# Two transformer blocks on one core: the order of splits, loads and bank reads in a seven-product down projection

## What was changed

On SyncE the raw load of unit 3 is issued ahead of that of unit 2. On ScalarE and VectorE the splits for ring entry 1, and the weight sums of unit 3, are made behind the gate unit before the last one; unit 2's weight split goes ahead of its ring split, and entry 4 is split before the loop. The last low part of the differences (`diff_low`) becomes a step of its own. In the loop on VectorE the ring split moves behind the reads of finished banks; at q = 14 the bank reads also come ahead of the next weight sums. Weight sums of units 14 to 16 wait only for the kept sums that they read. A table load of ScalarE moves to q = 15.

```diff
-                for q in range(LAST_UNITS):
+                for q in (0, 1, 3, 2, *range(4, LAST_UNITS)):
                     if q < 2:
                         slot_free((U_LAST + q) % 2, (U_LAST + q) // 2)
...
                     gate_up(u % 2, u // 2, GATE_UNITS - 2 + j, j)
-                    ring_high(j)
+                    if j == 0:
+                        ring_high(0)
+                        ring_high(1)
+                last_split(2)
+                ring_high(2)
                 diff_high(HC - 1)
-                act.preload_act_table_set("natural_log_exp_and_others")
-                ring_high(2)
                 ring_high(3)
-                for q in range(2, LAST_UNITS):
+                ring_high(4)
+                for q in range(Q_PAIR, LAST_UNITS):
                     last_split(q)
                     if q + 2 < RINGS:
                         ring_high(q + 2)
+                    if q == Q_P7 + 1:
+                        act.preload_act_table_set("natural_log_exp_and_others")
...
-                    if q == Q_P7:
-                        dve.wait_ge(t_kept, kept_count(Q_P7 - 1))
+                    if q < Q_P4:
+                        dve.wait_ge(t_kept, kept_count(Q_PAIR + (HC + js.stop - 1) // 2))
...
+                def diff_low(i):
                     dve.wait_ge(h_hi_ready, i + (2 * FC + 1))
...
                     gate_up(u % 2, u // 2, GATE_UNITS - 2 + j, j, HC - 1, False)
-                    ring_low(j)
+                    if j == 0:
+                        ring_low(0)
+                        ring_low(1)
+                        weight_sums(Q_PAIR)
+                last_low(2)
                 ring_low(2)
+                diff_low(HC - 1)
                 ring_low(3)
-                for q in range(2, LAST_UNITS):
-                    if Q_PAIR <= q + 1 < LAST_UNITS:
+                ring_low(4)
+                for q in range(Q_PAIR, LAST_UNITS):
+                    if q + 1 < LAST_UNITS and q != Q_P7:
                         weight_sums(q + 1)
                     last_low(q)
-                    if q + 2 < RINGS:
-                        ring_low(q + 2)
                     if q == Q_MIXED + 1:
                         dve.wait_ge(p_copied, 2)
                         for t in range(2):
...
                             dve.tensor_tensor(out_tok[:, t, T:D], bank[6 + t][:, :], out_tok[:, 2 + t, T:D], ALU.add).then_inc(c_steps, 1)
+                        weight_sums(q + 1)
+                    if q + 2 < RINGS:
+                        ring_low(q + 2)
                     if q == Q_P7 + 1:
```

More of the change, by code:

```diff
@@ L2121, in last_steps @@
                     gate_up((b + j) % 2, (b + j) // 2, j, j, 0, True)
+                diff_low(0)
                 with dve.Fori(1, GATE_UNITS // 2 - 1) as i:
@@ L2124, in last_steps @@
                         gate_up((b + j) % 2, i + (b + j) // 2, 2 * i + j, j, i, False)
+                    diff_low(i)
                 for j in range(2):
```

## The program it belongs to

```python
h = rms_norm_2(x, norm_ffn_pre_g[l])
f = (jax.nn.silu(h @ w_gate[l]) * (h @ w_up[l])) @ w_down[l]   # 512x2816 @ 2816x1024
x = x + rms_norm_2(f, norm_ffn_post_g[l])
```

## Where the time went without the edit

| what | value |
|---|---|
| median of three runs | 1868.54 us |
| profiled execution, its own time | 1867.69 us |
| span of its trace | 1866.0 us |
| TensorE (PE) busy | 1846.2 us, 99% |
| VectorE (DVE) busy | 1001.7 us, 54% |
| ScalarE (ACT) busy | 752.7 us, 40% |
| mean DMA rate | 102 GB/s |
| granted TensorE clock, mean | 0.998 |

### Its profile

One profiled execution on the slowest core, in us unless ns is written; L12 is line 12 of the kernel. 1 busy time (PEld: TensorE's weight loads), 2 busy tenths in 40 slices (PEclk: granted clock), 3 DMA queues, 4 the chain that ended last, 5 costly groups with the idle time before them and its releaser, 6 DMA issues.

```text
span 1866.0 us, 23874 instructions
## 1 busy us (share of the span) xinstructions
PE 1846.2 (99%) x9356; PEld 1521.4 (82%) x9356; DVE 1001.7 (54%) x1326; ACT 752.7 (40%) x1036; POOL 147.3 (8%) x130
## 2 busy tenths in 40 slices
PE   9999999999999999999999999999999999999997
PEld 7888888887778888888888888877878998888776
DVE  4444441356787555544444117655656475445778
ACT  6222321265444444522232115445665462222574
POOL 0000000034440200200000003000000000000000
PEclk9999999999999999999999999999999999999999
DMA  6333323242224232333332323433332333433433
GB/s 181 90 98 105 90 90 109 71 136 69 69 69 138 88 111 93 91 90 101 101 90 90 112 91 105 135 102 102 112 102 69 91 91 91 110 91 90 152 130 124
DMA packets 218819, 189.95 MB, mean 102 GB/s; under 512 B 7973, under 2 KB 192378, under 8 KB 218746
## 3 DMA queue, kind: packets, MB, share of 16 engines
q1 hardware_dynamic: 218048, 188.90, 33.0%
q10 hardware_dynamic: 698, 0.05, 0.0%
HBM read 178.44 MB, written 2.10 MB: 97 GB/s over the span
## 4 chain that ended last, share of the span: by engine, by line
PE 95%; DVE 3%; ACT 1%; issue 1%; DMA 0%; SPq 0%; DVEq 0%; ACTq 0%
PE bank L654 27%; PE bank L656 27%; PE bank L655 27%; PE bank L716 2%; PE bank L717 2%; PE bank L718 2%; PE bank L758 1%; PE bank L760 1%; PE bank L759 1%; PE bank L1208 1%; PE bank L1194 1%; ACT w_hi L1330 1%; PE bank L1223 0%; PE bank L1193 0%; PE bank L1227 0%
## 5 line engine op out<-in xcount | busy, mean ns | idle before, releaser
L654 PE MATMUL bank<-n_hi,w_hi 128*128 128x512 f32 (+1 forms) x1791 | 705.6, 394 | 0.5 <-DVE w_lo L1984 0.3
L656 PE MATMUL bank<-n_hi,w_lo 128*128 128x512 f32 (+1 forms) x1791 | 691.3, 386 | 0.0
L655 PE MATMUL bank<-n_lo,w_hi 128*128 128x512 f32 (+1 forms) x1791 | 690.9, 386 | 0.0
L1984 DVE TENSOR_TENSOR w_lo<-w_raw,w_hi 128x2048 fp32r<-128x2048 f32 x151 | 348.0, 2305 | 620.0 <-ACT w_hi L1330 619.8
L1330 ACT CAST w_hi<-w_raw 128x2048 fp32r<-128x2048 f32 x151 | 288.3, 1909 | 543.2 <-PE bank L656 526.1
L654 PEld LDWEIGHTS bank<-n_hi,w_hi 128*128 128x128 f32 x1791 | 336.5, 188 | 70.0 <-issue 4.4
L656 PEld LDWEIGHTS bank<-n_hi,w_lo 128*128 128x128 f32 x1791 | 336.4, 188 | 68.7
L655 PEld LDWEIGHTS bank<-n_lo,w_hi 128*128 128x128 f32 x1791 | 336.7, 188 | 66.9 <-issue 3.4
L654 PE MATMUL bank<-h_hi,w_hi 128*128 (+1 forms) x352 | 137.2, 390 | 0.2
L656 PE MATMUL bank<-h_hi,w_lo 128*128 (+1 forms) x352 | 136.9, 389 | 0.0
L655 PE MATMUL bank<-h_lo,w_hi 128*128 (+1 forms) x352 | 136.9, 389 | 0.0
(11 more groups left out here) (359 smaller groups left out, 2081.0 us busy)
## 6 DMA issues: line engine op xcount, KB each, us to landing
w_raw<-in_w_in SPq DMA_DIRECT2D x68, 512.0 KB, 4.6
w_raw<-in_ffn_down SPq DMA_DIRECT2D x44, 512.0 KB, 4.0
w_raw<-in_ffn_gate SPq DMA_DIRECT2D x43, 512.0 KB, 4.0
w_raw<-in_ffn_up SPq DMA_DIRECT2D x43, 512.0 KB, 5.1
w_raw<-in_w_gate SPq DMA_DIRECT2D x22, 512.0 KB, 4.0
w_raw<-in_w_up SPq DMA_DIRECT2D x22, 512.0 KB, 5.2
w_raw<-in_w_down SPq DMA_DIRECT2D x18, 512.0 KB, 4.5
w_raw<-in_w_kv_mem SPq DMA_DIRECT2D x16, 512.0 KB, 4.5
```

The lines of the kernel that those rows point to most:

```text
L654: pe.matmul(acc, w_hi, x_hi, start=start, stop=False)
L655: pe.matmul(acc, w_hi, x_lo, start=False, stop=False)
L656: return pe.matmul(acc, w_lo, x_hi, start=False, stop=stop)
L1984: dve.tensor_tensor(wlo[par][:, :], raw[par][:, :], whi[par][:, :].bitcast(F32), ALU.subtract).then_inc(w_lo_ready, 1)
```

## Timing with the edit

Run time stayed within half a per cent, down by 0.45%.

After the change the kernel takes 1859.59 us (median of six runs, 1859.24 to 1861.35) against 1868.46 us before (six runs, 1867.50 to 1869.22): ratio 0.9955, 95% interval 0.9942 to 0.9967, or 8.9 us less. The span of the traced execution fell from 1866.0 to 1857.5 us. VectorE's busy time is 1001.3 us against 1001.7, ScalarE's 752.3 against 752.7: no work was taken out, only waits.

What follows compares the result with a forecast made beforehand. The prediction took TensorE to set the pace in the last 117 us, the seven-product down projection. Its terms, 4.2 + 1.3 + 3.1 = 8.6 us off 1868.5, gave 1860.0 us, range 1857.5 to 1864.0.

Steps and rivals of the forecast that it cites:

- Early split of gated values: Down projection, second unit: split one gate unit sooner removes 3.9 us wait and 1.6 us slow clock, adds 1.3; net 4.2 us.
- the strongest way to a loss: Longer VectorE queue before unit 3's low part holds TensorE over 5 us, slow clock and later waits return; 1870 us, slower 0.02.
- The clock: Behind the second unit's 3.9 us wait: clock 0.61 for 4.0 us, 11 matmuls instead of about 18, costing 1.6 us.
- Load order: Down projection's start: unit 3's raw load, issued before unit 2's, feeds its weight sums in VectorE's idle time; no separate size.
- Mixed unit: Mixed unit of the down projection: bank reads ahead of one ring split (1.2 us) remove 1.1 us wait and 0.3 refill; 1.3 us.
- Third products: Third products of the down projection: narrower wait removes 2.2 and 1.4 us waits and about 0.5 us refill; net 3.1 us.
- little slack: Third products: VectorE's 2.29 us sums and low parts run back to back; units 15 and 17 each wait some 0.5 us.
- The sum: Whole down projection: 4.2 + 1.3 + 3.1 = 8.6 us off 1868.5.

## Review

### Why the prediction came out right, and where its steps were off

The time fell from 1868.46 to 1859.59 us, and 1860.0 was forecast. The main cause is that four waits of TensorE in the last 120 us, 8.6 us in all, shrank to three of 2.3 us in all, and that the slow clock behind the longest of them went: TensorE's time from the first product to the end of unit 17 fell by 7.99 us (106.89 to 98.90 us by the traces). The forecast gave the stage 117 us; by its first matmul it was 123 us long before the change, but no term of the sum used that length.

- Early split of gated values. Forecast: the 3.9 us wait and 1.6 us of slow clock go, a 1.3 us wait comes, net 4.2 us. Measured: 3.98 us. The new wait is 1.3 us by the view, but the starts of the matmuls around it lie 1.71 us apart where 0.23 is usual, a refill that the sum left out. The queue that the forecast put ahead of this wait was five ring splits; behind the last gate unit the trace shows three of them, with unit 2's low part, the last low part of the differences and the sums of unit 4. The wait of over 5 us at this place, named as the strongest way to a loss, did not come. With the changes around the last two gate units alone the kernel took 1863.48 us, and this stretch was 3.97 us shorter than before, the later ones as before. What the parts of that group (the early split, unit 2's weight split, the moved table load) give one by one was not measured.
- The clock. Before, 11 matmuls ran in the 4.0 us behind the 3.9 us wait, at a mean granted clock of 0.61: 0.50 for some 3 us, then full. After, without a wait ahead of the same unit, it ran at 1.00. With unit 2's raw load again issued ahead of unit 3's, a 5.4 us wait for another input stood there, and the clock was 0.50 for 6.0 us, 14 matmuls. So the slow clock belongs to the wait ahead of it and not to the place in the kernel; nor does a burst of loads alone bring it, as 410 GB/s from 1749.20 to 1751.00 us after the change went with a clock of 1.00. Behind the waits of 1.1, 1.4 and 2.2 us of the kernel before the clock was 1.00 too. In the trace with the 5.4 us wait the slow matmuls follow each other at 0.43 us (level of 1.2 GHz) and those ahead of the wait at 0.227 us (2.4 GHz; 32 starts in the 7.25 us from 1742.72 to 1749.97 us). The Trainium skill, "TensorE: Matmul & The Clock Gate", section "Part 1: The HAM clock gate", gives 426.7 and 215.7 ns from start to start for 512 columns. The trace agrees at the slow level; at the fast one it shows 227 ns, and there the measurement decides.
- Load order. The forecast counted it as what lets unit 3's sums run in idle time. That holds, and it is a condition of the gain: with unit 2's load first again the kernel took 1867.44 us, VectorE stood idle for 9.18 us ahead of unit 3's sums, waiting for that load, and the time from the first product to the end of unit 7 was 50.84 us against 47.94 before the change and 43.96 after.
- Mixed unit. Forecast 1.3 us from reading the banks ahead of a ring split, though the two terms named, a wait of 1.1 us and 0.3 us of refill, add to 1.4. Measured 1.13 us: unit 8 takes 5.72 us against 5.44 for a unit that waits for nothing, so 0.28 us stayed, about the refill that was counted as gone. The first product behind the bank read starts 0.38 us behind the one ahead of it and the next one 0.33 us later, where 0.23 is usual. With the narrower wait alone the unit stayed at 6.87 us, and with that wait and VectorE's loop changed together it took 5.73, so the gain is the order's.
- Third products. Forecast: the narrower wait takes away the 2.2 and 1.4 us waits with their refill, 4.1 us, and little slack gives back 1.0 us ahead of units 15 and 17, net 3.1; measured 2.89 us, with waits of 0.7 and 0.3 us ahead of these two units. The cause held: with the narrower wait alone, in the kernel before, units 12 to 17 took 32.30 us against 35.79. The step that failed is the reason for the waits that come back. I put them to VectorE's short slack as such. They come from one part of the change, the sums of unit 15 moved behind the bank reads at q = 14: with these sums ahead again, all else changed, the view lists neither wait, the units took 31.64 us, 1.26 us less and 4.15 us less than before, and the kernel 1858.26 us. Beside the narrower wait that part of the change costs time.
- The sum. 8.6 us were forecast and 8.9 measured, but the stage itself gave 8.05. All three terms came out 0.2 us smaller than forecast. That the total lay within 0.3 us is in part luck: 0.45 us of the traced difference come from the start of the stage, where nothing was changed and where traces scatter by 2.2 us, and the rest from the medians, which lie 0.4 us further apart than the two traced executions (1867.69 and 1859.24 us).

### What to carry to other kernels

When one engine makes the inputs of another in program order, ask of each wait in it not only what it waits for but what stands behind it: one wait for more kept sums than the instruction read cost 3.5 us, in two waits of TensorE. Moving work forward is safe only with its input: with the load of the early sums left in its old place, the stretch that had gained 3.98 us lost 2.90 us instead. Once a late instruction is made early, look again at the orders that were built around its lateness, and judge changes of about 1 us by stretches between marks in the trace, since the total scatters by more.

### What the runs showed that was not expected

- The cost of the slow clock was larger behind the longer wait, in one trace. Unit 1, 24 matmuls, took 7.2 us behind a wait of 3.9 us in the kernel before, 7.4 us behind the same wait with only the wait on kept sums narrowed and with only VectorE's loop and that wait changed, and 8.6 us behind a wait of 5.4 us with unit 2's load issued ahead of unit 3's, each from its first matmul to the cast of ScalarE that its end releases. A unit at full clock takes 5.44 us. Behind the wait of 1.3 us ahead of unit 3 the granted clock stayed at 1.00.
- Unit 3's raw load, issued 0.9 us behind unit 2's, landed 6.4 us after its issue (1745.87 to 1752.2 us). The same load issued with none beside it, at 1736.21 us in the kernel after the change, landed in 4.9 us (1741.1 us).
